# The chunk mask of an attention stage written by VectorE into PSUM in place of a one-row matmul

### What is the reference?

```python
CHUNK, Q_BLOCK, SEQ, MLA_HEADS = 64, 128, 512, 8
def attend(args):
    qn, qr, blk = args
    s = (jnp.einsum('bqhd,bkhd->bhqk', qn, k_nope)
         + jnp.einsum('bqhr,bkr->bhqk', qr, k_rope)).astype(jnp.float32) * scale
    q_chunk = (blk * Q_BLOCK + jnp.arange(Q_BLOCK)) // CHUNK
    mask = key_chunk[None, :] <= q_chunk[:, None]
    p = jax.nn.softmax(jnp.where(mask, s, neg), axis=-1).astype(v.dtype)
    return jnp.einsum('bhqk,bkhd->bqhd', p, v)
```

### What does the change do?

The one-row matmul is taken out, and so are the two constant rows that fed it; the second matmul of the scores now signals that they are ready. VectorE waits for them, writes -1e30 over the 64 by 64 hidden corner of the item's PSUM bank, waits for its own write through a new semaphore, and then takes the row maximum.

```diff
-C_SIGN, C_EARLY, C_LATE = C_FREQ + 1, C_FREQ + 2, C_FREQ + 2 + P
-N_CONST = C_LATE + P
+C_SIGN = C_FREQ + 1
+N_CONST = C_SIGN + 1
...
-    out[0, C_EARLY:C_EARLY + P] = np.arange(P) < CHUNK
-    out[0, C_LATE:C_LATE + P] = MASKED * (np.arange(P) >= CHUNK)
...
+            hidden = sem("hidden")
...
                     pe.matmul(ps, q_nope[:, h, qs], k_nope[:, h, keys], start=True, stop=False)
-                    pe.matmul(ps, q_rope[r:r + ROPE, h // 2, qs], k_rope[r:r + ROPE, keys], start=False, stop=True)
-
-                    pe.matmul(into[:, P * b:P * b + P], const[0:1, C_EARLY:C_EARLY + P],
-                              const[0:1, C_LATE:C_LATE + P], start=False, stop=True,
-                              skip_group_check=True).then_inc(scores_ready, 1)
+                    pe.matmul(ps, q_rope[r:r + ROPE, h // 2, qs], k_rope[r:r + ROPE, keys], start=False,
+                              stop=True).then_inc(scores_ready, 1)
...
                     dve.wait_ge(scores_ready, i + 1)
+
+                    dve.memset(score_bank[i % 3][0:CHUNK, P * b + CHUNK:P * b + P], MASKED).then_inc(hidden, 1)
+                    dve.wait_ge(hidden, i + 1)
                     dve.reduce_max(s[:, 0:1], score_bank[i % 3][:, 0:P * (b + 1)], AX.X).then_inc(peak, 1)
```

### Where does the old version spend its time?

The page is one execution under the profiler, slowest core; times in us unless marked ns, Lnnn a source line. Parts: engine busy times, 40 slices in busy tenths (PEclk is TensorE's granted clock), DMA queues, the critical chain, the costliest instruction groups (busy, mean ns, idle before and its releaser), DMA issues. The chain is left out here.

```text
span 1570.1 us, 17911 instructions
## 1 busy us (share of the span) xinstructions
PE 1481.4 (94%) x6975; PEld 1202.9 (77%) x6975; DVE 866.4 (55%) x1393; ACT 525.7 (33%) x678; POOL 76.0 (5%) x73
## 2 busy tenths in 40 slices
PE   7978999979999999997999969999989999999997
PEld 7866566778888888886788758888877888888885
DVE  5868366668677786735566634333445334343343
ACT  4523222344222231333667501122435223132231
POOL 0000000200000000010001310002110000000000
PEclk9989699969999999996999969899978999999997
DMA  8634200525656556423123120122111323232311
GB/s 275 178 93 157 72 1 28 162 79 161 205 171 192 183 167 207 160 82 109 54 70 98 45 71 28 54 81 108 54 54 54 107 81 108 81 107 81 106 54 54
DMA packets 173700, 166.17 MB, mean 106 GB/s; under 512 B 22574, under 2 KB 169020, under 8 KB 173372
## 3 DMA queue, kind: packets, MB, share of 16 engines
q1 hardware_dynamic: 173628, 165.18, 33.2%
HBM read 158.09 MB, written 7.08 MB: 105 GB/s over the span
## 5 line engine op out<-in xcount | busy, mean ns | idle before, releaser
L150 DVE TENSOR_TENSOR w_lo<-w_raw,w_hi 128x2048 fp32r<-128x2048 f32 (+1 forms) x97 | 221.2, 2281 | 107.5 <-ACT w_hi L145 107.3
L145 ACT ACTIVATE w_hi<-w_raw 128x2048 fp32r<-128x2048 f32 (+1 forms) x97 | 182.1, 1878 | 241.1 <-PE bank L157 229.1
L155 PE MATMUL bank<-h_hi_mlp,w_lo 128*128 128x512 f32 x512 | 206.1, 403 | 6.2 <-DVE h_lo_mlp L360 6.2
L155 PE MATMUL bank<-mlp_u_hi,w_lo 128*128 128x512 f32 x512 | 204.6, 400 | 0.0
L157 PE MATMUL bank<-h_hi_mlp,w_hi 128*128 128x512 f32 x512 | 203.3, 397 | 0.0
L156 PE MATMUL bank<-h_lo_mlp,w_hi 128*128 128x512 f32 x512 | 202.8, 396 | 0.0
L156 PE MATMUL bank<-mlp_u_lo,w_hi 128*128 128x512 f32 x512 | 201.6, 394 | 0.0
L157 PE MATMUL bank<-mlp_u_hi,w_hi 128*128 128x512 f32 x512 | 201.6, 394 | 0.0
L280 DVE SCALAR_TENSOR_TENSOR ada_acc<-ada_raw,c_act,ada_acc 128x256 f32<-128x256 f32 x280 | 138.8, 496 | 10.0
L155 PE MATMUL bank<-h_hi_gdn,w_lo 128*128 128x512 f32 x320 | 138.0, 431 | 0.0
L156 PE MATMUL bank<-h_lo_gdn,w_hi 128*128 128x512 f32 x320 | 129.9, 406 | 0.0
(11 more groups left out here) (307 smaller groups left out, 2156.3 us busy)
## 6 DMA issues: line engine op xcount, KB each, us to landing
w_raw<-in_ffn_w SPq DMA_DIRECT2D x64, 1024.0 KB, 5.5
ada_raw<-in_ada_w SPq DMA_DIRECT2D x44, 1024.0 KB, 5.3
w_raw<-in_gdn_w_in SPq DMA_DIRECT2D x16, 1024.0 KB, 5.9
w_raw<-in_mla_w_o SPq DMA_DIRECT2D x4, 1024.0 KB, 6.5
w_raw<-in_gdn_w_o SPq DMA_DIRECT2D x4, 1024.0 KB, 5.1
y<-in_x SPq DMA_DIRECT2D x1, 2048.0 KB, 7.8
v_tok<-in_ada_w SPq DMA_DIRECT2D x2, 1024.0 KB, 12.5
y<-in_ada_w SPq DMA_DIRECT2D x2, 1024.0 KB, 7.0
```

The costliest lines, as they stand in the source:

```text
L145: act.activation(w_hi[n % 2][:, 0:size[n]], w_raw[n % 2][:, 0:size[n]], ACT.Copy).then_inc(w_hi_ready, 1)
L150: dve.tensor_tensor(w_lo[n % 2][:, 0:size[n]], w_raw[n % 2][:, 0:size[n]], w_hi[n % 2][:, 0:size[n]].bitcast(F32), ALU.subtract).then_inc( ...
L155: pe.matmul(ps, s_lo, m_hi, start=first, stop=False)
```

### How long did it take before?

| | before |
|---|---|
| time, median of 3 runs | 1577.02 us (1575.32 to 1579.43) |
| the profiled execution | 1571.86 us, span 1570.1 us |
| PE (matmul) busy | 1481.4 us, 94% |
| PEld (weight load) busy | 1202.9 us, 77% |
| DVE busy | 866.4 us, 55% |
| ACT busy | 525.7 us, 33% |
| POOL busy | 76.0 us, 5% |
| DMA, share of 16 engines | 33.2% |

### Did it help?

The edit saved 1.3% of the run time.

The kernel after takes 1555.65 us (median of 4, 1555.13 to 1555.91), the kernel before 1576.76 us (median of 4): a ratio of 0.9867, with a 95% interval of 0.9856 to 0.9879. It is faster by 21 us. 14 us were forecast, and the range (1556 to 1569) ended 0.35 us too high.

What follows compares the result with a forecast made beforehand. TensorE was taken to bound the attention stage (busy 95.08 of 96 us); 10.9 + 4.0 = 14.9 us removed, less 1 us for stalls and drain, gave net 14 us, 1577.0 to 1563 us, range 1556 to 1569.

Steps and rivals of the forecast that it cites:

- the 5.5 mask matmuls inside it: Attention stage, half-clock stretch from about 171 to 194 us: 5.5 of 32 items at 0.72 us each, 4.0 us removed.
- 10.9 + 4.0 = 14.9 us removed: TensorE, attention stage: 26.5 one-row matmuls at 0.41 us plus 5.5 at 0.72 us leave the engine that sets the end.
- the one rival on the clock: Attention stage: TensorE stops for VectorE, two or more further half-clock stretches of 23 us; about 1584 us; slower given 0.02.
- The matmul's own price: TensorE, attention stage: one-row matmul from its start to the next weight load, 0.41 us at full clock, 0.72 at half.
- VectorE's part: Attention stage: 32 writes of 64 PSUM columns, 0.22 us each, 0.26 with the wait, 8.3 us in all, mostly hidden.
- just ahead of TensorE in every turn: Attention stage: VectorE done 0.04 to 0.2 us before TensorE in short turns (blocks 3 and 0), more in the others.
- 1 us off for stalls and drain: Attention stage: 1 us taken off the gain for VectorE's stalls and the drain, leaving net 14 us.

Runs made afterwards that it cites:

- both masks: The kernel before with its one-row mask matmul kept and VectorE's corner write and wait added; 1576.24 us (median of 10), ratio 1.0004.

### Why was the forecast right in direction and too small?

**The main cause that was missed.** The kernel got faster by 21.1 us where 14 us were forecast. In the profiled execution of the kernel before, TensorE ran at 1.2 GHz for 24 us of the attention stage (from 170 to 194 us of the span), and in that of the kernel after at 2.4 GHz throughout. The stage went from 99.7 to 77.5 us, 22.2 us less: 13.3 us for the mask matmuls' own time (32 x 0.415), less 1.1 us that VectorE's writes cost, and about 10 us for the low clock that went with them. The forecast had seen the stretch, but took it as given: it only priced the 5.5 mask matmuls inside it at 0.72 us instead of 0.41. The step that failed is this term, "10.9 + 4.0 = 14.9 us removed", which has no part for the 24 us of half clock that every matmul in the stretch went through. Nor did it weigh that the stretch could go away: the one rival on the clock had more such stretches come.

**That the one-row matmuls at the stage's start bring the clock down was shown both ways.** With the mask matmuls of the first four items alone taken over 128 rows (127 of them zero), the stage ran at full clock and took 88.6 instead of 99.7 us, and the kernel 1563.3 us against 1576.0. With one-row matmuls put back in the first four items alone of the kernel after, the clock fell again, for 17 us, and the stage went from 77.5 to 86.1 us; the kernel's median rose by 4.1 us there, which isn't clear of noise. In eight profiled kernels the stretch was there in all four that have mask matmuls of 1 or 32 rows at the start, and in none of the four that have none or 128-row ones. The other executions have a mean granted clock over the whole kernel, and it agrees: its medians are 0.932 to 0.935 in the kernels whose profile shows the stretch and 0.938 to 0.940 in those whose profile doesn't, and 24 us at half clock in 1577 us are worth 0.008. The kernel before had one execution at 1561.9 us (mean clock 0.943) and two near 1569 us (0.939 and 0.937) among 45, most of them near 1577 us, so the stretch may not come every time. A low time alone doesn't show that: the profiled execution with both masks took 1566.6 us and had the stretch.

**What it is in these matmuls was not settled.** TensorE reads as busy for 100% of the time just before the clock fell (2.00 of 2 us from 168 to 170 us), and so it does in the kernel after, where the clock did not fall. So the busy share in the profile doesn't tell. The Trainium skill, in "TensorE: Matmul & The Clock Gate", section "What's actually happening", says that the clock depends on how busy the array has been recently. The two levels agree with the traces (0.50 and 1.00); "busy" can't be what the rows call busy here. Taking the mask matmul over 32 rows instead of 1 changed nothing (1576.2 us, stretch present), 128 rows did; these also let the next weight load start under the matmul, so the same work passes in less time. The number of rows and the density of the work were not told apart.

**The matmul's own price was right.** 0.41 us at full clock was read from its start to the next weight load. A head of four items took 10.68 us with the one-row matmuls and 9.02 us with no mask at all, which is 0.415 us a matmul and 13.3 us in 32, where the forecast's rate gives 13.1.

**VectorE's part was right in sum, partly by luck.** The write was put at 0.22 us from the maxima's cost per column, 0.26 with its wait; it took 0.112, and 0.14 from its start to the maximum's. The forecast read VectorE as just ahead of TensorE in every turn and took 1 us off for stalls and drain, with no working for that 1 us. Without the write, and so without any mask, the stage took 76.4 instead of 77.5 us: 1.1 us. It is paid head by head, 0.12 us in each (9.14 against 9.02 us): TensorE's transposes in the turn of block 0 wait for VectorE. So the write was cheaper than put, and the slack was smaller than read. With the write added to the kernel before, where TensorE still ran the mask matmuls, nothing changed (ratio 1.0004, interval 0.9977 to 1.0030).

**The rival was the wrong way round.** The forecast's strongest way to the other side was that VectorE's thinner slack makes TensorE stop and the clock fall for two more stretches. The trace after has small stops (TensorE is busy for 73.2 of 77.5 us in the stage, and for 73.0 of 76.4 without the write) and no fall of the clock there. The clock did decide the size of the outcome, but through what was removed and not through what was added.

**The two traces also differ far from the change.** The gated DeltaNet stage, untouched, took 307.8 us after and 302.7 before, at mean clocks of 0.89 and 0.92. Its length ranged from 301.4 to 307.8 us over the eight profiles without order in what was changed, so these 5.1 us are not shown to come from the change. The medians differ by 21.1 us and the two profiled executions by 16.3, because the profiled execution of before was 5 us faster than its median; which stage that is in can't be seen.

### What carries over to other kernels?

A stretch of half clock in the stage that is changed is a term of its own in the sum: ask what TensorE does just before the clock falls, and whether the change removes it. In this stream a matmul of one row cost more than one of 128 rows with the same columns (0.41 against 0.27 us), since the weight load behind it waits. Before such a matmul is moved to another engine, it is worth trying it over all 128 rows with zeros below: in this kernel that edit alone, with no new work for VectorE, brought about two thirds of the gain (ratio 0.9915, interval 0.9888 to 0.9942, against 0.9867; 14.9 of 22.2 us in the stage).

### What did the runs show of the hardware?

- Four small matmuls at the start of a stage decided TensorE's clock for the next 17 to 24 us. The clock fell 2.5 to 3 us after the stage's first matmul in all four profiles that show it, and later one-row matmuls at full clock never brought it down (28 in the run with 128 rows in the first four items).
- In the attention stage a weight load was hidden under the matmul before it only where both fill 128 rows. A transpose's load started 0.22 us after a 128-row mask matmul and 0.41 to 0.42 us after a matmul of 1 or 32 rows with the same columns. The Trainium skill, in "TensorE: Matmul & The Clock Gate", section "The mechanism", says that a weight load overlaps matmuls in flight only when its row group differs; the same section also names loads into a background weight buffer as pulled ahead, which would fit the 128-row loads, but no run here tells. By row groups alone the traces go the other way: 128-row loads on the same rows did overlap, and the mask's load on row 0 waited in every head, those included whose rotary matmul lies on rows 64 to 127. The timeline before has both kinds of head, the idle time of the load being 0.76 us in each:

```profile
216.68 0.29 PEld L825 LDWEIGHTS bank<-const 1*128 1x128 f32 x2 [0.76 <-issue]
...
227.35 0.29 PEld L825 LDWEIGHTS bank<-const 1*128 1x128 f32 x2 [0.76 <-issue]
```

- VectorE's write of 64 by 64 values into PSUM took 0.112 us in all 32 cases, less than half of the 0.292 us of a maximum over 128 partitions and 128 columns read from there.
